# Four PSUM evacuations of the DeltaNet section moved from ScalarE to VectorE, with a new issue order

**Profile.** How to read it: one execution, slowest core, us unless ns; L and a number is a source line. 1 busy time by engine, 2 the same in 40 slices (tenths; PEclk the granted TensorE clock), 3 DMA queues, 4 the chain that set the end, 5 groups by cost and what they waited for, 6 DMA issues and landing times.

```text
span 1174.2 us, 21396 instructions
## 1 busy us (share of the span) xinstructions
PE 1160.8 (99%) x9032; PEld 1132.8 (96%) x9032; DVE 774.3 (66%) x1119; ACT 518.7 (44%) x815; POOL 63.7 (5%) x48
## 2 busy tenths in 40 slices
PE   9999999999999999999999999999999999999997
PEld 9999999999999999899999788999999999999997
DVE  6987575757667643576657776456875667675664
ACT  6445334435435443333366355342453435353454
POOL 0000000000000210000014200310000000000003
PEclk9999999999999999999999999999999999999998
DMA  5322312123312332117120012322222122223222
GB/s 195 124 72 99 108 64 99 63 100 108 105 48 100 99 125 81 55 54 74 57 93 2 2 73 84 94 85 89 81 83 108 64 100 90 94 87 108 73 73 81
DMA packets 39216, 99.66 MB, mean 85 GB/s; under 512 B 12113, under 2 KB 15569, under 8 KB 39121
## 3 DMA queue, kind: packets, MB, share of 16 engines
q1 hardware_dynamic: 38064, 95.93, 25.6%
q10 hardware_dynamic: 1056, 2.36, 0.5%
HBM read 92.84 MB, written 5.44 MB: 84 GB/s over the span
## 4 chain that ended last, share of the span: by engine, by line
PE 95%; DVE 2%; ACT 1%; issue 1%; DMA 0%; POOLq 0%; DVEq 0%; POOL 0%; SPq 0%
PE ps L887 35%; PE ps L854 22%; PE ps L803 21%; PE ps L999 10%; PE ps L1412 4%; PE ps L767 1%; PE ps L1426 1%; ACT x_hi L1494 1%; PE ps L1323 1%; DVE h L2096 1%; DVE w_lo L2034 0%; PE ps L969 0%; PE ps L1023 0%; DMA h<-x_t 0%; ACT d_decay L1816 0%
## 5 line engine op out<-in xcount | busy, mean ns | idle before, releaser
L887 PE MATMUL ps<-x_hi,s_hi 128*128 128x296 f32 (+1 forms) x576 | 171.4, 298 | 0.2
L887 PE MATMUL ps<-x_hi,s_lo 128*128 128x296 f32 (+1 forms) x576 | 170.9, 297 | 0.0
L887 PE MATMUL ps<-x_lo,s_hi 128*128 128x296 f32 (+1 forms) x576 | 170.6, 296 | 0.0
L803 PE MATMUL ps<-x_hi,w_hi 128*128 128x296 f32 (+1 forms) x608 | 135.6, 304 | 0.3 <-DVE x_lo L2039 0.3
L803 PE MATMUL ps<-x_lo,w_hi 128*128 128x296 f32 (+1 forms) x608 | 131.9, 298 | 0.0
L803 PE MATMUL ps<-x_hi,w_lo 128*128 128x296 f32 (+1 forms) x608 | 131.7, 298 | 0.0
L887 PE MATMUL ps<-t_hi,s_hi 128*128 128x296 f32 (+1 forms) x432 | 128.4, 297 | 0.0
L887 PE MATMUL ps<-t_hi,s_lo 128*128 128x296 f32 (+1 forms) x432 | 128.2, 297 | 0.0
L887 PE MATMUL ps<-t_lo,s_hi 128*128 128x296 f32 (+1 forms) x432 | 128.0, 296 | 0.0
L2133 DVE TENSOR_TENSOR s_lo<-s_sum,s_hi 128x1024 fp32r<-128x1024 f32 x72 | 88.2, 1225 | 44.3 <-ACT s_hi L1481 41.6
L887 PEld LDWEIGHTS ps<-x_hi,s_hi 128*128 128x128 f32 x576 | 108.4, 188 | 0.6 <-issue 0.6
(11 more groups left out here) (335 smaller groups left out, 2462.7 us busy)
## 6 DMA issues: line engine op xcount, KB each, us to landing
raw<-weights SPq DMA_DIRECT2D x150, 512.0 KB, 3.6
raw<-weights SPq DMA_DIRECT2D x16, 384.0 KB, 3.6
S<-states SPq DMA_DIRECT2D x1, 2048.0 KB, 10.1
new_state<-S ACTq DMA_DIRECT2D x1, 2048.0 KB, 8.6
y_t<-h SPq DMA_DIRECT2D x4, 336.0 KB, 2.3
h<-x_t SPq DMA_DIRECT2D x4, 296.0 KB, 4.4
h<-x_t SPq DMA_DIRECT2D x2, 592.0 KB, 7.0
raw<-weights SPq DMA_DIRECT2D x4, 256.0 KB, 4.9
```

What stands on the lines that cost most here:

```text
L803: last = nc.tensor.matmul(ps[:, slot if out is None else out, half, 0:w_half], w[:, slot, k, :], x[:, k, a:a + w_half], start=(k == 0 and ...
L887: last = nc.tensor.matmul(out, w[:, k, :], x[:, k, :], start=(start and k == 0 and r == 0), stop=(k == KT // 2 - 1 and r == 2), skip_group ...
```

**Old kernel.**

| | us |
|---|---|
| median of 3 runs | 1176.01 (1175.0 to 1176.43) |
| profiled execution | 1176.01 |
| its span | 1174.2 |
| TensorE matmul busy | 1160.8 (99% of the span) |
| VectorE busy | 774.3 (66%) |
| ScalarE busy | 518.7 (44%) |
| GpSimd busy | 63.7 (5%) |

**Task.**

```python
a_mat = einsum('bhncd,bhnsd->bhncs', k * beta, k) * decay * strict
m_mat = eye(chunk) + a_mat
rhs = concatenate([v * beta, k * beta * exp(gc)], axis=-1)
sol = triangular_solve(m_mat, rhs, lower=True, unit_diagonal=True)
u_c, w_c = sol[..., :DV], sol[..., DV:]
att = einsum('bhncd,bhnsd->bhncs', q, k) * decay
def step(s, xs):                       # scan over the chunks
    v_new = u_i - w_i @ s
    o = (q_i * exp(gc_i)) @ s + att_i @ v_new
    s = s * exp(g_last) + (k_i * exp(g_last - gc_i)).T @ v_new
    return s, o
```

**Change tried.** Four evacuations of each of the tiles 1 to 4 leave ScalarE for VectorE: the transposed values (`tok`, PSUM bank 5 to `U_`), the level-6 product (`low`, to `t_small`), the negated level-6 block of the inverse (`up`), and U (`end`, to `U_`). The negated W of `end` stays on ScalarE. The semaphore `v_ready` is dropped, since `tok_ready` now covers all three results of `tok`. The string ORDER is another interleaving of the same 209 letters, and so the order of the steps changes on every engine.

```diff
@@ -193,9 +193,9 @@
 
 
 ORDER = (
-    "pqqpttpqpppaqppqbagggabzqpzaapgbagpaggqbafbgaabaafqbbapaabaababpapafbaqzfbafbqabfaqzfabqaqbafbabzf"
-    "aqabbafatsbatbapbapabbaspbabspbsaasnsbabsspapbpababstazbazastzabaasbtbabsaasbtsasscacscsacawahssas"
-    "sshswsshhwssw"
+    "pqpqppqtptpaqppqpbgagagqbgqgabagabaagbzfbagpaaqbazabfaabazabapaabfaqfabqabapzfqbababaffbabzabpafcb"
+    "pfababafqabqsqpatazsbtabzsasbppabbapspbsapssbabcabapbabsztaabtsnbatsbaabsasbacasbassatssaaacswsass"
+    "swhhssswshhsw"
 )
 
 
@@ -583,7 +583,7 @@
 
         xo_hi_ready = sem("xo_hi_ready"); xoh_ready = sem("xoh_ready"); xoc_ready = sem("xoc_ready"); c_stored = sem("c_stored")
         names = ("qk_sq qk_sq_hi qk_sq_lo norms_ps qk_log qk_factor o_log o_factor qk_normed gates_ps d_diff e_ready eg_ready "
-                 "qg_ready diffs facs f_ready tok_ps tok_ready v_ready gram_ps kk_ps at_ready "
+                 "qg_ready diffs facs f_ready tok_ps tok_ready gram_ps kk_ps at_ready "
                  "att_ready wt_ps u_ps nwt_ready u_ready vn_ps vn_ready o_ps o_evac s_ps s_ready osq_ready on_ps "
                  "o_ready vnt_ready ss_ps os_ready vn4_ps att4_ps gx_ready gsum_ps ek_ready rhs_ready neg_vn_ps vx_ready s4_ps s4_ready "
                  "s_scaled o_gated").split()
@@ -1105,7 +1105,6 @@
                 if t == 1:
                     pe.wait_ge(s["qk_log"], 4)
                 if t >= 2:
-                    pe.wait_ge(s["v_ready"], t - 1)
                     pe.wait_ge(s["att_ready"], 4 if t == 2 else 5)
                     pe.wait_ge(s["eg_ready"], 4 if t == 2 else 5)
                 for hd in range(H):
@@ -1124,7 +1123,6 @@
                         pe.wait_ge(psum_free, U_OUT - 1 + t)
                     elif t == 2 or t == 4:
                         pe.wait_ge(s["tok_ready"], 2 if t == 2 else 3)
-                        pe.wait_ge(s["v_ready"], 1 if t == 2 else 2)
                     else:
                         pe.wait_ge(s["eg_ready"], t)
                     for hd in range(H):
@@ -1259,7 +1257,6 @@
                     return
                 pe.wait_ge(s["y_ready"][p][0], base + LEVELS[t] - 1)
                 pe.wait_ge(s["tok_ready"], t + 1)
-                pe.wait_ge(s["v_ready"], t)
                 for hd in range(H):
                     last = mm(heads(a, n)[:, hd, :], KBG[p][0:n, hd, :], inverse(t)[:, hd, 0:n])
                 last.then_inc(s["wt_ps"], 1)
@@ -1313,7 +1310,6 @@
                 if j == 1:
                     pe.wait_ge(w_lo_ready, U_OUT + 2)
                     pe.wait_ge(s["tok_ready"], 5)
-                    pe.wait_ge(s["v_ready"], 4)
                 w_half = half_of(LATE)
                 for k in range(k0, k1):
                     for r, (w, lo) in enumerate(((w_hi, False), (w_hi, True), (w_lo, False))):
@@ -1847,32 +1843,6 @@
                 if t == 0 or lq[0] == 5:
                     turned(t, *lq)
 
-            def low(t, lq):
-                l, q = lq
-                p, a, b, base = chain_at(t)
-                if l == 6:
-                    act.wait_ge(s["t1_ps"][p][q], base + l)
-                    nc.scalar.copy(t_small(t)[HALF_P:P], small_bank(a)[HALF_P:P]).then_inc(s["t1_ready"][p][q], 1)
-
-            def up(t, lq):
-                l, q = lq
-                p, a, b, base = chain_at(t)
-                if l == 6:
-                    act.wait_ge(s["p_ps"][p][q], base + l)
-                    nc.scalar.activation(inverse(t)[0:HALF_P, :, HALF_P:P], small_bank(b)[0:HALF_P], ACT.Copy,
-                                         scale=-1.0).then_inc(s["y_ready"][p][q], 1)
-
-            def tok(t, i):
-                n = TILES[t][1]
-                if i == 0 or t == 0:
-                    return
-                act.wait_ge(s["tok_ps"], t + 1)
-                if t == 2:
-                    act.wait_ge(s["s4_ps"], H)
-                if t >= 3:
-                    act.wait_ge(s["s_ps"], t - 1)
-                nc.scalar.copy(U_[t % 2][0:n], heads(5, P)[0:n]).then_inc(s["v_ready"], 1)
-
             def end(t, i):
                 n = TILES[t][1]
                 p, a, b, base = chain_at(t)
@@ -1882,8 +1852,6 @@
                 if t >= 3:
                     act.wait_ge(s["vn_ps"], t - 2)
                 nc.scalar.activation(NWT[p][:, :, 0:n], heads(a, n), ACT.Copy, scale=-1.0).then_inc(s["nwt_ready"], 1)
-                act.wait_ge(s["u_ps"], t)
-                nc.scalar.copy(U_[p][0:n], heads(b, P)[0:n]).then_inc(s["u_ready"], 1)
 
             def o_norm(t, b, n):
 
@@ -1978,7 +1946,7 @@
             def nothing(t, i):
                 pass
 
-            steps = {"prep": prep, "tok": tok, "start": start, "low": low, "up": up, "flip": flip, "end": end, "scan": scan, "first": first, "states": nothing,
+            steps = {"prep": prep, "tok": nothing, "start": start, "low": nothing, "up": nothing, "flip": flip, "end": end, "scan": scan, "first": first, "states": nothing,
                      "silu": silu, "cast": cast, "heads": lambda t, i: x_heads(t), "weights": weights_split, "store": store}
             for name, t, i in delta_rest("ACT"):
                 steps[name](t, i)
@@ -2467,9 +2435,8 @@
                 if t >= 3:
                     dve.wait_ge(s["wt_ps"], t - 2)
                     dve.wait_ge(s["s_ps"], t - 1)
-                if t == 0:
-                    V.tensor_copy(u_first[0:n], heads(5, P)[0:n])
-                else:
+                V.tensor_copy(u_of(t)[0:n], heads(5, P)[0:n])
+                if t:
                     V.tensor_tensor(KBG[p][0:n], heads(4, P)[0:n], over_cols(f_cum[0:n, t, :], P), ALU.mult)
                 V.tensor_tensor(kg_of(t)[0:n], heads(4, P)[0:n], over_cols(f_rest[0:n, t, :], P),
                                 ALU.mult).then_inc(s["tok_ready"], 1)
@@ -2585,10 +2552,10 @@
                 l, q = lq
                 n = TILES[t][1]
                 p, a, b, base = chain_at(t)
+                dve.wait_ge(s["t1_ps"][p][q], base + l)
                 if l == 6:
-                    return
-                dve.wait_ge(s["t1_ps"][p][q], base + l)
-                if t:
+                    V.tensor_copy(t_small(t)[HALF_P:P], small_bank(a)[HALF_P:P]).then_inc(s["t1_ready"][p][q], 1)
+                elif t:
                     V.tensor_tensor(t_small(t), small_bank(a), small_mask(l).unsqueeze(1).to_broadcast([P, H, HALF_P]),
                                     ALU.mult).then_inc(s["t1_ready"][p][q], 1)
                 else:
@@ -2600,14 +2567,15 @@
                 l, q = lq
                 n = TILES[t][1]
                 p, a, b, base = chain_at(t)
-                if l == 6:
-                    return
                 dve.wait_ge(s["p_ps"][p][q], base + l)
                 if l == 1:
                     dve.wait_ge(s["y_first"][p], t // 2 + 1)
                 else:
                     dve.wait_ge(s["y_ready"][p][q], base + l - 1)
-                if l == 5:
+                if l == 6:
+                    V.tensor_scalar(inverse(t)[0:HALF_P, :, HALF_P:P], small_bank(b)[0:HALF_P], -1.0, None,
+                                    ALU.mult).then_inc(s["y_ready"][p][q], 1)
+                elif l == 5:
                     for r in DIAGONAL:
                         last = V.tensor_tensor(inverse(t)[r, :, r], y_small(t)[r], small_bank(b)[r], ALU.subtract)
                     last.then_inc(s["y_ready"][p][q], 1)
@@ -2616,6 +2584,13 @@
                 else:
                     y = pair(XY[p][:, 1], q, n)
                     V.tensor_tensor(y, y, half_bank(a + q, 1, n), ALU.subtract).then_inc(s["y_ready"][p][q], 1)
+
+            def end(t, i):
+                n = TILES[t][1]
+                p, a, b, base = chain_at(t)
+                if t:
+                    dve.wait_ge(s["u_ps"], t)
+                    V.tensor_copy(U_[p][0:n], heads(b, P)[0:n]).then_inc(s["u_ready"], 1)
 
             def with_gate(t, src, cols):
                 return V.scalar_tensor_tensor(qo[:, :, cols], src, v("o_norm"), z[:, :, cols], ALU.mult, ALU.mult)
@@ -2715,7 +2690,7 @@
             def nothing(t, i):
                 pass
 
-            steps = {"prep": prep, "tok": tok, "start": start, "low": low, "up": up, "flip": flip, "end": nothing, "scan": scan, "first": first, "states": nothing,
+            steps = {"prep": prep, "tok": tok, "start": start, "low": low, "up": up, "flip": flip, "end": end, "scan": scan, "first": first, "states": nothing,
                      "silu": silu, "cast": cast, "heads": lambda t, i: x_heads(t), "weights": weights_split, "store": nothing}
             for name, t, i in delta_rest("DVE"):
                 steps[name](t, i)
```

**Estimate beforehand.** The prediction took TensorE to bound the kernel where the change acts, and summed 1176.0 + 0.7 (later level-6 copy in tile 4) - 0.3 (fewer blocked moments) to about 1176.4 us, in a range from 1172.3 to 1181.0 us.

**Effect.** New time over old: 1.0055, so slower.

| | before | after |
|---|---|---|
| median of 5 runs, us | 1175.37 (1175.0 to 1176.43) | 1181.98 (1180.8 to 1183.8) |
| ratio | | 1.0055, 95% interval 1.0042 to 1.0068 |
| profiled execution, us | 1176.01 | 1185.38 |
| its span, us | 1174.2 | 1183.5 |
| VectorE busy, us | 774.3 | 787.8 |

The changed kernel is 6.6 us slower. The last row of the table is the sum of the waits ahead of TensorE's matmuls, as the timelines show them in brackets.

The account below looks back on a forecast made before the run.

Parts of the forecast that it names:

- What bounds the stretch: From 612 to 735 us TensorE bounds the kernel, busy for 119.42 of 123 us; only 3.6 us idle can be won.
- The moved work: Four evacuations in each of four tiles: ScalarE sheds about 7.6 us, VectorE gains 8.7 us, neither directly in the time.
- The end at tile 4's level 6: The level-6 product's copy, in VectorE's queue behind the state update and gate, comes some 0.7 us later, added to the time.
- The string of steps is interleaved anew and always has another stream ready for TensorE, which hides most such shifts: From 612 to 735 us, most shifts of work on VectorE and ScalarE stay hidden beside TensorE; no separate size given.
- The 0.3 us gained from fewer blocked moments: ScalarE's queue no longer holds up the chains and one semaphore goes: 0.3 us off TensorE's 3.6 us of idle time.
- The way to slower that was named: VectorE, near saturation, holds up one chain after another, 3 to 5 us in all; chance of slower 0.30.

**Why the prediction was wrong, and what the time went to.**

The prediction was 1176.4 us, no change, with a range of 1172.3 to 1181.0 us; the kernel took 1182.0 us against 1175.4 us. Main cause: the new interleaving makes VectorE late at the opening of tile 2's inverse, because its products with the level mask there meet GpSimd's work. TensorE stands still for 2.85 us. With the new order alone, the evacuations left on ScalarE, the same stall was 2.84 us, so it is not the moved work. With GpSimd's first product held back until VectorE was through, the kernel took 1178.7 us: 3.3 us of the 6.6 us are gone. The rest of the loss is further waits for VectorE, most of which come with the order too.

- **What bounds the stretch: right.** TensorE was busy for 119.4 of 123 us, and the time is its matmuls plus its idle time. Idle time in the section went from 3.1 to 9.4 us, up 6.3 us, against a measured 6.6 us; the profiled execution itself was 9.4 us longer, and the 3 us between go with TensorE's clock, as told below. In the kernels with GpSimd held back the two agree: with GpSimd's product held back the idle time was 6.6 us and the kernel 3.2 us slower than before; with the first cast moved too, 5.9 and 2.8 us. With the order alone and with the evacuations alone they do not: idle time rose by 9.8 and 6.7 us, the medians by 14.0 and 10.6 us. In their profiles TensorE was at half its clock for about 14 us of the section, in the kernel before for about 3 us.
- **The moved work: right in size.** 8.7 us were estimated and 8.7 us measured on VectorE (copies of 128x512 at 682 and 685 ns, of 64x256 at 428 and 412 ns). What it missed is that VectorE's busy time rose by 13.5 us, from 774.3 to 787.8 us. Some 3 us of the rest are the eight mask products, which no line of the change touches: they went from 420 to 805 ns on average.
- **The end at tile 4's level 6: right in kind, too large.** Some 0.7 us more wait were forecast behind VectorE's state update and gate. The wait went from 0.46 to 0.87 us, so 0.4 us. With GpSimd held back and the first cast moved, and level 6 evacuated by ScalarE again, it fell to 0.46 us and the time did not move (1178.6 against 1178.2 us), as ScalarE was then 0.87 us late with W.
- **"The string of steps is interleaved anew and always has another stream ready for TensorE, which hides most such shifts": this is the step that failed.** It was taken over from the order before. The new one has three places where no stream is ready: tile 2's opening (2.85 us), the stretch behind the gate and the first low part of the convolution (1.58 us), which took 1.08 and 1.81 us beside GpSimd instead of 0.51 and 0.71 us, and the paired levels of tiles 3 and 4, where VectorE is busy for 9.97 of 10 us and TensorE waits 0.57, 0.53 and 0.53 us.
- **The 0.3 us gained from fewer blocked moments: no such gain in the sum.** One such moment is real, but only within the new order: with this order and the evacuations left on ScalarE, TensorE waited 3.77 us for tile 1's value copy behind the norm factors, and the kernel took 1189.5 us. So the order needed the move, and the move needed an order: with the old order and the evacuations on VectorE the kernel took 1186.1 us. Neither half is fast by itself, and a sum of their separate costs would have been wrong too.
- **The way to slower that was named, VectorE holding up chain after chain for 3 to 5 us: right in kind for the second half of the loss, but it was put down to VectorE's load.** Behind the first stall TensorE waited for VectorE for 1.58, 0.57, 0.53, 0.53 and, at level 6, 0.87 us. With the new order alone, VectorE's load as it was before, the same five waits were 0.90, 1.46, 0.53, 0.53 and 0.46 us. So of these the moved work added 0.68 us, which is the length of the copy of U that now stands in VectorE's queue, and 0.41 us at level 6, and it took 0.89 us off the second. When the first cast was moved to where GpSimd is quiet, the wait of 1.57 us went and one of 0.53 us, 25 us later, grew to 1.64 us; the time hardly moved (1178.2 us). No run takes these waits away, so their share is read from the traces and not from a time.

How the first stall arises can be read from the chain of work that ended last in the changed kernel (start, duration, what):

```profile
643.50 0.17 DVE d_t L2521
643.68 0.87 issue
644.54 2.04 DVE d_t L2521
...
646.97 1.64 DVE d_inv L2533
```

L2521 is a product with the level mask, L2533 the first step of the inverse; the first two lines together are the first product, 1.04 us. Undisturbed, each L2521 takes 0.42 us and so does L2533. GpSimd scaled the state until 644.25 us and multiplied with the group mask from 644.32 to 646.29 us and from 646.26 to 648.34 us. The first L2521 ended at 644.5, the second at 646.58 and L2533 at 648.61 us: each of the three ended 0.3 us behind the end of one GpSimd instruction. Of the 4.7 us that they took, 3.4 us were waiting. Before the change GpSimd was idle from 643.05 to 643.83 us, and both mask products began in that gap (at 643.23 us, 0.85 us for the two). The Trainium skill, in GPSIMD Engine Reference, section Specifications, says that GpSimd shares its SBUF interfaces with VectorE, with contention for VectorE instructions that have two SBUF inputs. The trace agrees: L2521 (two SBUF inputs) took 2.03 us beside a GpSimd product, while the addition of PSUM to S, 128x1024, took 1.22 us beside one and 1.20 us with GpSimd idle.

The profiled execution of the changed kernel was 1185.4 us, 3.4 us above the median, and there the granted clock tells the rest: in the last microsecond of the 2.85 us of standing still it fell to half of full speed, 1.2 of 2.4 GHz, and stayed there from about 648.4 to 655 us, and a group of 32 64x64 products took 1.97 us instead of 1.15 us. With matmuls put into the stall, so that TensorE stood for only 1.06 us, the clock fell too and the time was no better (1183.2 us). What the clock costs in the median can only be estimated, from the executions with one and the same mean clock of 0.997: they took 1174.9 to 1176.9 us (median 1176.4) in the kernel before, 1180.8 to 1182.0 us (1181.2) in the changed one and 1178.5 to 1179.2 us (1178.9) with GpSimd's product held back. So at an equal clock the loss is nearer 5 us than 6.6 us, and holding GpSimd back gives about 2.3 us of the 3.3 us; the rest would be the clock.

**What to carry to other kernels.**

- When work is moved between engines and the order is changed with it, look in the new order for each instruction of VectorE with two SBUF inputs that can lie beside a long GpSimd instruction. A wait of GpSimd on VectorE's short step is cheap: here one took 3.3 us off.
- "Another stream hides it" is a property of one order. Where VectorE is as busy as here (76% of the section before, 82% after), read it again for the new one, and price the stretch by what each engine has queued ahead of the step that TensorE needs.

**What the runs showed of the hardware.**

- VectorE instructions that read two SBUF tensors hardly advanced while a GpSimd instruction ran beside them. Those that take 0.42 us alone ended 0.3 us behind the end of GpSimd's and took 1.04, 2.03 and 1.64 us; one of 0.72 us ended 0.6 us behind and took 1.81 us. GpSimd lost little: 1.90 us alone became 1.97 and 2.08 us, 1.27 us became 1.51 us.
- The granted clock fell to half behind a stretch of narrow matmuls (16 partitions of weights) and an idle time of only 1.06 us. In the kernel before it was at half from about 711 to 714 us, where the longest waits of TensorE from 705 us on were 0.46 us.
- Some 1.8 us more of those narrow matmuls (2.94 us instead of 1.15 us) put into a stall of TensorE cost nothing measurable: the ratio to the kernel before was 1.0039 to 1.0073, against 1.0042 to 1.0068 without them.
